# One block instead of eleven in a two-part transformer kernel, with other PSUM banks in feed-forward and experts

**Profiler page.** How to read it: one execution, slowest core, us unless ns; L and a number is a source line. 1 busy time by engine, 2 the same in 40 slices (tenths; PEclk the granted TensorE clock), 3 DMA queues, 4 the chain that set the end, 5 groups by cost and what they waited for, 6 DMA issues and landing times. The chain is left out here.

```text
span 2040.1 us, 34471 instructions
## 1 busy us (share of the span) xinstructions
PE 1961.3 (96%) x14152; PEld 1707.8 (84%) x14152; DVE 1430.2 (70%) x1858; ACT 1088.0 (53%) x1637; POOL 336.3 (16%) x187
## 2 busy tenths in 40 slices
PE   6999998999999999999979999998999989999999
PEld 5888887899788788889869988887998988888887
DVE  5785765675676567666756666765676758999997
ACT  5444672554544444446545554444455447777775
POOL 1660005000264026400140004610000000000000
PEclk9999999999999999999999999998999989999999
DMA  9655430343665366534205446654333318999994
GB/s 359 257 225 186 145 124 24 126 166 124 227 246 208 137 255 245 194 137 166 83 11 202 164 157 251 231 185 112 124 124 120 139 62 325 369 365 378 371 370 192
DMA packets 56246, 402.46 MB, mean 197 GB/s; under 512 B 6360, under 2 KB 6544, under 8 KB 7840
## 3 DMA queue, kind: packets, MB, share of 16 engines
q1 hardware_dynamic: 51504, 370.74, 48.4%
q0 software_dynamic: 4592, 29.58, 4.3%
HBM read 399.23 MB, written 1.06 MB: 196 GB/s over the span
## 5 line engine op out<-in xcount | busy, mean ns | idle before, releaser
L279 DVE TENSOR_TENSOR weights_split<-ring,weights_split 128x1024 fp32r<-128x1024 f32 x696 | 928.6, 1377 | 174.8 <-ACT weights_split L269 174.4
L269 ACT CAST weights_split<-ring 128x1024 fp32r<-128x1024 f32 x696 | 694.5, 1050 | 234.6 <-PE ps L296 217.1
L294 PE MATMUL ps<-weights_split,act_hi 128*128 128x512 f32 (+1 forms) x960 | 358.6, 374 | 22.2 <-DVE weights_split L279 17.2
L295 PE MATMUL ps<-weights_split,act_hi 128*128 128x512 f32 (+1 forms) x960 | 351.8, 366 | 0.0
L296 PE MATMUL ps<-weights_split,act_lo 128*128 128x512 f32 (+1 forms) x960 | 351.8, 366 | 0.0
L294 PE MATMUL ps<-act_hi,weights_split 128*128 128x256 f32 x992 | 291.8, 294 | 9.8 <-PEq L327 4.6
L296 PE MATMUL ps<-act_hi,weights_split 128*128 128x256 f32 x992 | 284.1, 286 | 0.0
L295 PE MATMUL ps<-act_lo,weights_split 128*128 128x256 f32 x992 | 284.1, 286 | 0.0
L294 PEld LDWEIGHTS ps<-weights_split,act_hi 128*128 128x128 f32 x960 | 182.3, 190 | 54.3 <-DVE weights_split L279 17.2
L296 PEld LDWEIGHTS ps<-weights_split,act_lo 128*128 128x128 f32 x960 | 182.0, 190 | 32.4
L295 PEld LDWEIGHTS ps<-weights_split,act_hi 128*128 128x128 f32 x960 | 182.5, 190 | 29.8
(11 more groups left out here) (532 smaller groups left out, 3043.6 us busy)
## 6 DMA issues: line engine op xcount, KB each, us to landing
ring<-stream SPq DMA_DIRECT2D x348, 1024.0 KB, 4.9
stretch<-ada_in POOLq DMA_DIRECT2D x24, 1024.0 KB, 5.5
act_lo_room<-mem_in SPq DMA_DIRECT2D x2, 1024.0 KB, 6.1
consts<-w_consts SPq DMA_DIRECT2D x1, 1376.0 KB, 7.7
x<-x_in SPq DMA_DIRECT2D x1, 1024.0 KB, 4.9
stretch<-mem_in POOLq DMA_DIRECT2D x1, 1024.0 KB, 9.8
bias_t<-bias_scratch POOLq DMA_DIRECT2D x1, 1024.0 KB, 7.2
out<-x SPq DMA_DIRECT2D x4, 256.0 KB, 2.1
```

Source lines behind the costliest of these rows:

```text
L269: core.nc.scalar.copy(self.hi[:, self.place(i), part], core.slot(chunk)[:, part]).then_inc(self.rounded.sem, 1)
L279: core.nc.vector.tensor_tensor(self.lo[:, self.place(i), part], core.slot(chunk)[:, part], self.hi[:, self.place(i), part].bitcast(F32), A ...
L294: nc.tensor.matmul(out, lhs[0], rhs[0], start=start, stop=False, **kw)
L295: nc.tensor.matmul(out, lhs[0], rhs[1], start=False, stop=False, **kw)
```

**Old kernel.**

- Time, median of 3 runs: 2042.1 us (2040.38 to 2043.52)
- Span of the profiled execution: 2040.1 us
- TensorE matmul busy: 1961.3 us (96%)
- TensorE weight load busy: 1707.8 us (84%)
- VectorE busy: 1430.2 us (70%)
- ScalarE busy: 1088.0 us (53%)
- GpSimd busy: 336.3 us (16%)
- HBM read: 399.23 MB, 196 GB/s over the span

**Reference program.**

```python
def reference(...):
    x = first_block(x, mem, ...)     # 2 layers: ffn1, mixing (attention + RWKV), cross-attention, ffn2
    return second_block(x, c_2, ...) # mLSTM + differential attention, then experts

# the gated feed-forward of a layer, as the kernel computes it
#   h = rmsnorm(x, g);  x = x + 0.5 * (silu(h @ w_gate) * (h @ w_up)) @ w_down
# the experts
    for e in range(N_EXPERTS):
        act = jax.nn.silu(hf @ w_gate[e]) * (hf @ w_up[e])
        y = y + combine[:, e:e + 1] * (act @ w_down[e])
```

**Patch.** The load and the ten stages of the two layers are written into one block, `core.block`. Where a stage's start leaned on the end of the block before, an engine now waits on a semaphore of the one thing it needs. The five inputs of the load are waited for one by one, and the queue's order has the first weight chunks between them. The last two activation blocks of the following stage are rounded when the block of x is final, and the mixing input's first products take the blocks in the order in which they become final. The feed-forward's sum banks move from 0 to 3 to 3 to 6, and its gate and up banks from 4 to 6 to 0 to 2. In the experts, the sum banks become 2, 3 and 6, 7 instead of 4, 5 and 6, 7, and the transposed hidden part takes banks 4 and 5 instead of 2 and 3. The second block keeps two blocks of its own.

```diff
-def load_stage(core, first):
-    with nc.Block(no_gpsimd_drain=True) as block:
-            for dst, src in first:
-                sp.dma_start(dst, src).then_inc(loaded.sem, 16)
-            for c in range(RING):
-                core.fill(sp, c)
-            sp.wait_ge(loaded.sem, loaded.at(16 * len(first)))
+def load_stage(core, x, params, consts, table):
+    @core.block.sync
+    def _(sp):
+        sp.dma_start(*x).then_inc(core.x_loaded.sem, 16)
+        sp.dma_start(*params).then_inc(core.params_loaded.sem, 16)
+        for c in range(2):
+            core.fill(sp, c)
+        sp.dma_start(*consts).then_inc(core.consts_loaded.sem, 16)
+        core.fill(sp, 2)
+        for dst, src in table:
+            sp.dma_start(dst, src).then_inc(core.table_loaded.sem, 16)
+        for c in range(3, RING):
+            core.fill(sp, c)
...
     def inner_bank(j, t):
-        return ps[:, 4 + (2 * j + t) % 3, :]
+        return ps[:, (2 * j + t + 2) % 3, :]
...
-        block = ctx.enter_context(nc.Block(no_gpsimd_drain=True))
+        block = core.block
...
+                    if (j, half, t) == (0, 0, 1) and key[0] == "ffn2":
+                        acts.await_made(pe, 6)
...
-                            ins = products(nc, ps[:, 2 * t + half, :],
+                            ins = products(nc, ps[:, 3 + 2 * t + half, :],
...
+            if start == 0:
+                pe.wait_ge(core.consts_loaded.sem, core.consts_loaded.at(16))
             if table:
+                pe.wait_ge(core.table_loaded.sem, core.table_loaded.at(core.table_loaded.n))
...
+                pool.wait_ge(core.used, max(start, 1))
...
+            if start == 0:
+                act.wait_ge(core.x_loaded.sem, core.x_loaded.at(16))
+                act.wait_ge(core.params_loaded.sem, core.params_loaded.at(16))
             acts.round(act, range(acts.begun, 4))
...
-            for i in range(ahead.begun if ahead else 0):
-                act.wait_ge(x_final.sem, x_final.at(i + 1))
-                ahead.round(act, [i])
+            if ahead:
+                ahead.made_by(x_final)
+                ahead.round(act, range(ahead.begun))
...
+    def await_made(self, eng, blocks):
+        sem, base = self.made
+        eng.wait_ge(sem, base + blocks)
...
-        for k in [self.order[i] for i in places]:
+        for i in places:
+            k = self.order[i]
+            if self.made:
+                self.await_made(act, i + 1)
...
-                if c >= 4:
+                if c == 3:
+                    acts.await_made(pe, 5)
+                elif c >= 4:
...
-                    for k in range(KB):
+                    order = BLOCK_ORDER if c == 0 else range(KB)
+                    for k in order:
...
+            dve.wait_ge(b.tokens_mixed.sem, b.tokens_mixed.at(b.tokens_mixed.n))
+            sp.wait_ge(core.used, STREAM_AT["xattn_kv", layer][0])
+            pe.wait_ge(b.products_taken.sem, b.products_taken.at(b.products_taken.n))
+            pe.wait_ge(b.values_taken.sem, b.values_taken.at(b.values_taken.n))
+            pe.wait_ge(b.tokens_mixed.sem, b.tokens_mixed.at(b.tokens_mixed.n))
...
+            act.wait_ge(b.core_done.sem, b.core_done.at(1))
             weights.round(act, 1)
             weights.round(act, 2)
...
             weights.subtract(dve, 1)
+            dve.wait_ge(b.core_done.sem, b.core_done.at(1))
             centre_y()
...
         def sums_bank(tile, half):
-            return ps[:, 4 + 2 * (tile % 2) + half, :]
+            return ps[:, 2 + 4 * (tile % 2) + half, :]
...
-            return ps[:, (6, 7, 0, 1, 2, 3, 4, 5)[o], 0:S]
+            return ps[:, (6, 7, 0, 1, 4, 5, 2, 3)[o], 0:S]
...
-                    ins = nc.tensor.transpose(ps[:, 2 + u % 2, f * SLOTS:(f + 1) * SLOTS], prod[:, u % 2, f * P:(f + 1) * P],
+                    ins = nc.tensor.transpose(ps[:, 4 + u % 2, f * SLOTS:(f + 1) * SLOTS], prod[:, u % 2, f * P:(f + 1) * P],
```

More of the change, by code:

```diff
@@ L159, in __init__ @@
         self.released = self.sem("chunk_released")
+        self.block = None
         self.vchain = Chain(nc.vector, self.sem("vector_chain"))
@@ L221, in refill @@
             self.fill(sp, c + RING)
-def load_stage(core, first):
-    nc = core.nc
-    loaded = core.sig("first_inputs_loaded", 16 * len(first), of_dma=True)
-    with nc.Block(no_gpsimd_drain=True) as block:
-        @block.sync
-        def _(sp):
-            for dst, src in first:
-                sp.dma_start(dst, src).then_inc(loaded.sem, 16)
-            for c in range(RING):
-                core.fill(sp, c)
-            sp.wait_ge(loaded.sem, loaded.at(16 * len(first)))
+def load_stage(core, x, params, consts, table):
+    core.x_loaded = core.sig("x_loaded", 16, of_dma=True)
+    core.params_loaded = core.sig("params_loaded", 16, of_dma=True)
+    core.consts_loaded = core.sig("consts_loaded", 16, of_dma=True)
+    core.table_loaded = core.sig("table_inputs_loaded", 16 * len(table), of_dma=True)
+    @core.block.sync
[10 more added lines that the diff above has]
+            core.fill(sp, c)
 class Splitter:
@@ L330, in ffn_stage @@
         table = TablePart(core, modulation[0], ctx, scratch, h) if scratch is not None else None
-        part_bank, table_banks = 4 + (2 * steps - 3) % 3, (4 + (2 * steps - 2) % 3, 4 + (2 * steps - 1) % 3)
+        part_bank, table_banks = (2 * steps - 1) % 3, (2 * steps % 3, (2 * steps + 1) % 3)
         sums = h[:, :, :].rearrange("p k t -> p (k t)").rearrange("p (t n) -> p t n", t=TT)
@@ L394, in turn_sums @@
                     for t in range(TT):
-                        nc.tensor.matmul(ps[:, o // 2, (o % 2) * S + t * P:(o % 2) * S + (t + 1) * P],
+                        nc.tensor.matmul(ps[:, 3 + o // 2, (o % 2) * S + t * P:(o % 2) * S + (t + 1) * P],
                                          sums[:, t, o * P:(o + 1) * P], core.const("ident"), is_transpose=True,
@@ L407, in last_down_proj @@
                     for f in range(2):
-                        ins = products(nc, ps[:, o // 2, (o % 2) * S:(o % 2 + 1) * S],
+                        ins = products(nc, ps[:, 3 + o // 2, (o % 2) * S:(o % 2 + 1) * S],
                                        [v[:, f, o * P:(o + 1) * P] for v in w],
@@ L498, in _ @@
                     for half in range(2):
-                        nc.scalar.copy(sums[:, 0, half * 512:(half + 1) * 512], ps[:, half, :]).then_inc(sums_moved.sem, 1)
+                        nc.scalar.copy(sums[:, 0, half * 512:(half + 1) * 512], ps[:, 3 + half, :]).then_inc(sums_moved.sem, 1)
                     weights.round(act, 3 * j + 5)
@@ L556, in _ @@
                         nc.vector.tensor_copy(sums[:, 1, half * 512:(half + 1) * 512],
-                                              ps[:, 2 + half, :]).then_inc(sums_moved.sem, 1)
+                                              ps[:, 5 + half, :]).then_inc(sums_moved.sem, 1)
                     weights.subtract(dve, 3 * j + 5)
@@ L571, in _ @@
                     dve.wait_ge(core.used, used_by(3 * steps - 1))
-                nc.vector.scalar_tensor_tensor(x[:, o, :], ps[:, o // 2, (o % 2) * S:(o % 2 + 1) * S], 0.5,
+                nc.vector.scalar_tensor_tensor(x[:, o, :], ps[:, 3 + o // 2, (o % 2) * S:(o % 2 + 1) * S], 0.5,
                                                x[:, o, :], ALU.mult, ALU.add).then_inc(x_final.sem, 1)
@@ L584, in __init__ @@
         self.begun = begun
+        self.made = None
         self.rounded = core.sig(f"act_rounded_{turn}", KB)
@@ L591, in __init__, with made_by @@
         self.inverted = core.sig(f"act_root_inverted_{turn}", 1)
+    def made_by(self, final):
+        self.made = final.sem, final.base
+    def await_made(self, eng, blocks):
+        sem, base = self.made
+        eng.wait_ge(sem, base + blocks)
     def round(self, act, places):
-        for k in [self.order[i] for i in places]:
+        for i in places:
+            k = self.order[i]
+            if self.made:
+                self.await_made(act, i + 1)
             self.core.nc.scalar.activation(self.hi[:, k, :], self.src[:, k, :], ACT.Copy,
@@ L751, in mix_in_stage @@
     b.removal_products = core.sig("removal_products_ready", TT)
+    b.products_taken, b.values_taken, b.tokens_mixed = by_vector, taken, mixed
     with ExitStack() as ctx:
@@ L816, in product_chunk @@
                             lhs, mov = [t[:, k, m * P:(m + 1) * P] for t in w], [t[:, k, :] for t in (hi, lo)]
-                        ins = products(nc, out[:, m, :], lhs, mov, k == 0, k == KB - 1)
+                        ins = products(nc, out[:, m, :], lhs, mov, k == order[0], k == order[-1])
                 ins.then_inc(core.used, 1)
@@ L1189, in rwkv_stage @@
     out_done = core.sig("own_outputs_ready", TT)
+    b.core_done = core.sig("core_outputs_ready", 1)
     mem_loaded = core.sig("memory_loaded", 16, of_dma=True)
@@ L1635, in from_state @@
                     for hd in range(2):
-                        mm(out_bank(t, hd)[half(cp), q, :], RY[half(hd), c - 1, q, :], old[half(hd), q, :],
```

(19 more changed lines are left out.)

**Estimate beforehand.** The prediction took TensorE to bound the kernel, busy for 1961.3 of 2040.1 us. From 2042.1 us it took 11 us for waits at block ends and 5 us for the start: 2026 us, between 2018 and 2035 us.

**Outcome.** Run time went down by 1.2%.

| | before | after |
|---|---|---|
| Time, median | 2042.07 us (2040.38 to 2043.52, 4 runs) | 2016.81 us (2014.14 to 2020.86, 4 runs) |
| Ratio | | 0.988, 95% interval 0.9866 to 0.9893 |
| Span of the profiled execution | 2040.1 us | 2014.2 us |
| TensorE matmul busy | 1961.3 us | 1957.0 us |
| TensorE idle (span less busy) | 78.8 us | 57.2 us |

The kernel is 25.3 us faster, 9 us more than was forecast and just outside the range. In the profiled executions TensorE's idle time fell by 21.6 us, and its busy time by 4.3 us, with the same 14152 matmuls: the same work took less busy time.

What follows compares the result with a forecast made beforehand.

Steps and rivals of the forecast that it cites:

- start: Kernel's beginning: with single waits the first matmul comes near 12 us instead of 17.19 us, which gives 5 us.
- TensorE's waits at seven block ends: Stage ends out of the feed-forwards, into and out of the cross-attention: 13.9 us of waits, about 11 us come out.
- banks: Other PSUM bank division: moves no work, keeps first products out of banks still read; in the experts it brings nothing.
- only its idle stretches can be given back: Whole kernel: TensorE is busy for 1961.3 of 2040.1 us, so a gain can come only from its idle time.
- I put what stays at a fifth, so about 11 us come out: Seven stage ends: of 13.9 us, a fifth stays because the last two activation blocks can still be waited for.
- The way to the other side: Overlapping stages: engines' early next-stage work and shared transfer bandwidth bring waits back, near 2046 us; given little, slower 0.04.

**Why the time fell by 25 us where 16 were forecast.**

**The main cause** of the faster kernel is that TensorE no longer stands still at the ends of the stages. Before, it waited 14.8 us there, in nine places, out of 2042 us. Put back alone in the changed kernel, the block ends cost some 18 us of the 25.3 us gained (ratio 0.9967 to the kernel before, where the whole change has 0.988): the waits themselves, and the half clock around the ends of some of them. The rest is the start.

Both traces have the same 14152 matmuls, so the start of each can be held against its own in the other trace. With the half clock taken out, that gives what each stage end brought:

| source | forecast | shown | by |
|---|---|---|---|
| start | 5 us | 4.75 us | first matmul at 12.44 instead of 17.19 us; with the new load alone the kernel took 4.7 to 8.8 us less |
| TensorE's waits at seven block ends | 11 us | 12.1 us | starts of the same matmuls: 1.87, 2.05 and 1.70 us behind the feed-forwards, 1.71 and 1.69 us into and 1.57 and 1.55 us out of the cross-attention |
| two small block ends, into RWKV | 0 us | 1.0 us | the same |
| half clock | 0 us | 5.1 us | one stretch of 3.4 us in the two layers instead of four; 5.3 us by the averages over 55 and 4 executions |
| waits for nothing that the profile shows | 0 us | 3.0 us | 15.6 instead of 18.6 us in the two layers |
| banks | 0 us | 0 us | ratio 1.0 (0.9989 to 1.0011) with the banks alone |
| sum | 16 us | 26.0 us | the two spans differ by 25.9 us, the medians by 25.3 us |

**What held.** The waits at the seven block ends and the start were the bulk of the gain, and both came out near their sizes. The banks were forecast to be worth nothing by themselves, and a kernel with them alone takes the same time within 2.2 us.

**The step that failed: "only its idle stretches can be given back".** The forecast took each wait at its length and had no term for TensorE's clock. But TensorE's busy time fell too, by 4.3 us for the same matmuls. In the trace of before, a wait of 2.1 to 2.4 us at a stage's end was followed in four of the five such places, 0.3 to 1.1 us after TensorE took up work again, by 3.4 us at half clock (from 380, 711, 909 and 1070 us on), and each such stretch costs 1.7 us more. The trace after has one such stretch in the same work, in another place. That is 5.1 us, and the range was missed by 1.2 us. The page's slices don't show it: in a slice of 51 us, 3.4 us at half clock are still a 9; TensorE's granted clock by stretches of a few microseconds does. That it follows from TensorE's idle time and not from the blocks was tested: the kernel before, with all its block ends and additional matmuls in the waits that nobody reads, is *faster*, ratio 0.9977 (0.9967 to 0.9987) in 12 executions and 0.9985 (0.9971 to 1.0) in 10 before that, and its clock lost 22.4 us where the kernel before lost 28.7 us beside it. In the traces of four kernels with the waits, half clock came at 14 of 20 stage ends; in two traces with the waits filled, at none of 10. Across 25 executions of the kernel before, the 5 with a mean clock of 0.984 took 2045.5 us on average and the 4 with 0.987 took 2040.3 us: differences between executions of one kernel go largely with the clock.

**The other missing term: waits for nothing that the profile shows.** They fell from 18.6 to 15.6 us in the two layers, most of them in RWKV, and the forecast had nothing for them. The fall goes with the block ends: the traces of six kernels with block ends have 18.6 to 20.7 us of such waits, the two with one block (the change, and the change with TensorE waiting for all of x) 15.6 and 14.7 us. Why they fell stays open.

**A term that was a little off: "I put what stays at a fifth, so about 11 us come out".** Of 13.9 us of waits in seven places 12.1 us came out, so what stays is an eighth. The last two activation blocks are still waited for, as was forecast: behind the first feed-forward two of the next stage's products come 0.2 us late each, just when VectorE has the seventh and the eighth block ready. A wait for all of x put back at five stage ends made 7.3 us of waits, 1.9 us behind a feed-forward, where a block end made 2.3 to 2.4 us; so most of a block end's cost is the tail of x. The two small block ends weren't in the sum.

**The start came out by another route than was said.** The forecast had the first weight chunk land near 8.7 us and the first matmul 3.4 us behind that. It is the start of the activation work that moved the matmul: from 10.81 to 6.06 us, with 6.38 us from there to the first matmul in both kernels. ScalarE took up the first weight chunk at 8.96 us straight from its activation work, without idle time, so the chunk's landing set nothing. That both routes give 12 us was luck.

The Trainium skill (*TensorE: Matmul & The Clock Gate*, "Part 1: The HAM clock gate") says of the clock that "the default state is throttled, and activity releases the throttle", and that the point of change shifts from run to run. The traces agree: the first matmuls of the kernel, after 17.19 and 12.44 us without any, start 0.43 us apart, about nine of them, and those behind them 0.23 us; and of the waits of one length at the stage ends, some were followed by half clock and some weren't. In its "Terms" the same page of the Trainium skill reckons the cost as the time at reduced clock times the missing share. So 3.4 us at half speed come to the 1.7 us above, where matmuls of 128x512 start 0.43 instead of 0.23 us apart.

**The way to the other side** that was named, engines taking up the next stage's work ahead of the tail that TensorE needs, didn't happen: VectorE still makes the blocks of x final 0.73 us apart, as before.

**What stays open.** The clock's 5.3 us by averages have only 4 executions for the kernel after, in steps of 2 us each, and the 5.1 us come from one trace of each kernel; the sum's closeness to the measured time should not be read as finer than 2 us. The gain was not taken apart by one block with the old banks or with the old order of the activation blocks.

**What to carry to other kernels.**

Where one engine is busy for 96% of the span, go through its waits by what ended them: a few rows with a sequencer as the releaser, at each stage's end, are a meeting of all engines, and what it hides is the tail of the slowest one. Replace it by waits for the single block that the next product needs, begin with the blocks that are finished first, and choose the banks so that these products have a place to go. None of it brought anything while the meeting stood, and waiting for all blocks instead of the one gave back some 10 of the 25 us; whether the new order and the new banks are both needed was not tried. For an engine with a granted clock, count behind each wait of about 2 us also the clock of the next few microseconds, in stretches short enough to see it. And compare starts of the same instruction, not only waits: the view of waits showed none where two products came 0.2 us late.

**What the hardware showed that was not expected.**

- Idle stretches of TensorE of only 2.1 to 2.4 us between long dense work were enough to bring the half clock for 3.4 us, from 0.5 us before work resumed to 1.1 us after, at 14 of 20 stage ends in four traces. With additional matmuls in them, which left 0.7 to 1.0 us idle, it came at none of 10 in two traces, and the lost clock was 22.4 and 24.4 us instead of 28.7 and 30.0 us.
- Half clock also came without an idle stretch: in the changed kernel it began at 289.7 us, after 3.5 us in which TensorE counts as busy all along, most of it with four matmuls of 64x128, four of 128x256 and sixteen of 128x2.
- Additional matmuls on the bounding engine made the kernel 2.7 to 6.7 us faster.
- In the RWKV stages with their many matmuls of 64x64, TensorE stands still for up to 1.9 us again and again with no semaphore behind it (the rows with "issue"). Most of the gaps sit about 127 matmuls apart or twice that, and when the code ahead of them has changed they move by a few matmuls, whatever the matmul is.
